# Experts: gate and up as one product of 512 columns, a slab holding four row blocks of both

## The chip, the cores and the metric

The kernel runs on one core of one Trainium2 chip. The metric is the device time of one execution in microseconds; of several runs the median is given. The profile is of one execution, taken by the hardware profiler; its span goes from the first to the last instruction of that execution.

## What is computed

Two transformer-like blocks in sequence on 256 tokens of width 1024, all in 32-bit floats. The change touches only the end of the second block, a mixture of experts with 4 groups of 4 experts, each expert 1024 -> 256 -> 1024:

```
def _hier_moe(h, w_r1, b_r1, w_r2, b_r2, w_gate, w_up, w_down):
    ...
    hid = jax.nn.silu(jnp.einsum('nd,edf->nef', hf, w_gate)) * jnp.einsum('nd,edf->nef', hf, w_up)
    hid = hid * combine[..., None].astype(hid.dtype)
    out = jnp.einsum('nef,efd->nd', hid, w_down)
```

A token goes to one group and to the best two of its experts; `combine` holds their weights and is zero for the others.

## The kernel before

**Precision.** Each weight matrix is split into a high and a low part, and each product is made of three matmuls: high x high, high x low, low x high. `high()` on ScalarE copies a slab into `w_hi` (L533), `low()` on VectorE subtracts it from the raw slab into `w_lo` (L540), and `product()` on TensorE issues the three matmuls (L561).

**Slabs.** All weights stream through a ring as slabs of 128 partitions x 8 x 256 values, 1 MB each, loaded by SyncE's queue (SP) in the order in which they are used. A load waits until the slab that had its place is used (`slab_used`, counted up by TensorE). In the experts stage ("moe") the ring has 8 raw places and `w_hi` 5, so the load of slab s waits for slab s - 8, and the high split of slab s for slab s - 5. `after(step, u)` on ScalarE and VectorE splits all slabs up to five places behind the one named.

**The experts stage.** The tokens are gathered by group into 128 slots each (`xgs`, and `xgo` for tokens that overflow a group), so there are 5 x 4 = 20 units u, each one expert on one set of slots. `MOE_ORDER` (L464 to L468) gives the order of the slabs, three in a unit: gate(u), down(u - 2), up(u). TensorE works in the loop at L2760: `tile_product("gate", u)` into bank 0 (256 columns), `tile_down(u - 2)` into two banks (512 columns each), `turn_hidden(u - 1)` (two transposes of the hidden values of the unit before, into bank 2), in units 4 to 8 two transposes of a one-hot matrix into bank 3, then `tile_product("up", u)` into bank 1. In unit 0 the combine weights are made ready between gate and up (L2767). After the last unit the results are scattered back to the tokens.

**The other engines, unit by unit.** ScalarE (loop at L1544): Silu of bank 0 into `silued` (L1551), high splits, `hidden_high(u - 1)` (the high part of the turned hidden values, L1534), in each fourth unit `result_high`, in units 4 to 8 the copy of the one-hot transpose (L1567). VectorE (loop at L2245): low splits, `hidden_low(u - 1)` (L2226), `gate_up(u)`, which multiplies `silued` by bank 1 into `hidden` (L2239), in each fourth unit `result_low`. Each engine works strictly in the order of its code, and an instruction that waits holds up all behind it.

Of the kernel before, what the change touches and what calls it, by code (L numbers as in the profile page):

```python
# [14 lines left out]
P = 128  # L15
# [115 lines left out]
def program(nc, dram, out, plan):  # L131
# [332 lines left out]
    MOE = SLAB["moe"]  # L464
    MOE_ORDER = []
    for u in range(NU):
        MOE_ORDER += [("gate", u)] + ([("down", u - 2)] if u >= 2 else []) + [("up", u)]
    MOE_ORDER += [("down", NU - 2), ("down", NU - 1)]  # L468
    MOE_SLAB = {step: MOE + i for i, step in enumerate(MOE_ORDER)}


    MORE_HI = 5
# [476 lines left out]
    @block.sync  # L949
    def _(sp):  # L950
        sp.dma_start(x[:, :, :], dram["x"][0].rearrange("(t p) d -> p t d", p=P)).then_inc(loads["x"], 16)

        def load_slab(s, src, **dims):
            if FREED_BY[s] is not None:
                sp.wait_ge(slab_used, FREED_BY[s] + 1)
            dst = RAWS[SLOT[s]]
            if dims:
                dst = dst.rearrange("p (n a) c -> p n (a c)", **dims)
            w = SW // len(src) if isinstance(src, list) else SW
            for a, part in enumerate(src) if isinstance(src, list) else [(0, src)]:  # L960
                sp.dma_start(dst[:, :, a * w:(a + 1) * w] if w < SW else dst, part).then_inc(slab_loaded[SLOT[s]], 16)

        def load_units(name, gate, up, down):
            n = UNITS[name][0]
            first = SLAB[name]
            load_slab(first, gate(0))
            load_slab(first + 1, up(0))
            for e in range(n):
                if e < n - 1:
                    load_slab(first + gate_at(name, e + 1), gate(e + 1))  # L970
                    load_slab(first + up_at(name, e + 1), up(e + 1))
                load_slab(first + down_at(name, e), down(e), n=2)

        load_slab(0, weights("w_in", C_MQ, SW))
        b_in = dram["b_in"][0]
        row_load(sp, "g_mix", vector_rows(dram["g_norm_mix"][0]))
        row_load(sp, "b_qk", vector_rows(b_in[C_MQ:C_MV]))
        row_load(sp, "b_nq", vector_rows(b_in[C_NQ:C_KV]))
        row_load(sp, "b_merge", vector_rows(b_in[C_MERGE:C_MERGE + 2 * D]))
        tile, at = ROW["b_kv"]  # L980
        sp.dma_start(rows[at:at + 3, tile, :], vector_rows(b_in[C_KV:C_KV + 3 * N_KV])).then_inc(loads["rows"], 16)
        sp.dma_start(rows[at + 3:at + 4, tile, :], vector_rows(b_in[C_KV + 4 * N_KV:C_KV + 5 * N_KV]))\
            .then_inc(loads["rows"], 16)
        row_load(sp, "conv", dram["conv_qk"][0].rearrange("j (n p) -> (j n) p", p=P))
        row_load(sp, "g_head", vector_rows(dram["g_mlstm_head"][0]))
        row_load(sp, "g_ffn", vector_rows(dram["g_norm_ffn"][0]))
        row_load(sp, "pe", dram["pe_cmp"][0].rearrange("j (n l) d -> (j n) (l d)", l=2))

        for name, matrix, c, n in STREAM:
            if name == "ffn":  # L990
                down = dram["w_down"][0].rearrange("(n p) d -> p n d", p=P)
                load_units(name, lambda e: weights("w_gate", e * SW, SW), lambda e: weights("w_up", e * SW, SW),
                           lambda e: down[:, 2 * e:2 * e + 2, :])
                continue
            if name == "moe":
                for step, u in MOE_ORDER:
                    e = u
                    if u >= NEXP:
                        if u == NEXP and step == "gate":
                            sp.wait_ge(*moe_vec.done("over_i"))  # L1000
                            group = sp.value_load(over_i[0:1, 0:1], min_val=0, max_val=NGRP - 1)
                        e = group * PERG + (u - NEXP)
                    matrix = dram["w_" + step + "_2"][0]
                    matrix = matrix[e:e + 1] if u < NEXP else matrix[bass.ds(e, 1)]
                    if step == "down":
                        load_slab(MOE_SLAB[step, u], matrix.rearrange("a (n p) d -> p (a n) d", p=P), n=2)
                    else:
                        load_slab(MOE_SLAB[step, u], matrix.rearrange("a (k p) f -> p (a k) f", p=P))
                continue
            for j in range(n):  # L1010
                if SLAB[name] + j:
                    load_slab(SLAB[name] + j, kv_weights(j) if name == "kv" else weights(matrix, c + j * SW, SW))
            if name == "kv":

                sp.wait_ge(loads["rev"], 16)

                sp.dma_start(dram["rev_copies"], spread(dram["rev"], (0, P), (1, REV))).then_inc(loads["copies"], 16)
                sp.wait_ge(loads["copies"], 16)
                src = bass.AP(tensor=dram["rev_copies"].tensor, offset=P - 1,
                              ap=[[REV - 1, P], [P * REV, NH], [1, T]])  # L1020
                sp.dma_start(strip[:, :, :], src).then_inc(loads["strip"], 16)
        for t in range(TT):
            for c in range(2):
                sp.wait_ge(*moe_vec.done("y", t, c))
                sp.dma_start(out.rearrange("z (t p) d -> p (z t) d", p=P)[:, t, c * 512:(c + 1) * 512],
                             x[:, t, c * 512:(c + 1) * 512]).then_inc(stored, 16)
        sp.wait_ge(stored, 16 * 2 * TT)
# [62 lines left out]
    def _(act):  # L1090
# [438 lines left out]
        def after(step, u):  # L1529
            high(act, min(MOE_SLAB[step, u] + 1 + MORE_HI, SLABS))  # L1530
# [12 lines left out]

        for u in range(NU):  # L1544
            g = u // PERG
            act.wait_ge(slab_used, MOE_SLAB["gate", u] + 1)
            if u == 0:
                act.wait_ge(*moe_vec.done("weigh_s"))
            if u >= 2:
                act.wait_ge(*moe_vec.done("h", u - 2))  # L1550
            act.activation(silued[u % 2][:, :], bank[0][:, 0:SW], ACT.Silu, scale=weigh_s[:, g, 0:1])\  # L1551
               .then_inc(*moe_act.did("silu", u))
            after("gate", u)
            if u:
                hidden_high(u - 1)
            if u >= 2:
                after("down", u - 2)
                if (u - 2) % PERG == PERG - 1:
# [6 lines left out]
            if 4 <= u < 4 + NT:  # L1565
                act.wait_ge(*moe_pe.done("onehotT", u - 4))
                act.activation(onehotT[:, u - 4, :], bank[3][:, 0:T], ACT.Copy).then_inc(*moe_act.did("onehotT", u - 4))  # L1567
            after("up", u)
        hidden_high(NU - 1)
        result_high(NGRP)  # L1570

# [2 lines left out]
    def _(vec):  # L1574
# [646 lines left out]
        def after(step, u):  # L2221
            low(vec, min(MOE_SLAB[step, u] + 1 + MORE_HI, SLABS))
# [11 lines left out]
                    .then_inc(*moe_vec.did("y_lo", g, c))  # L2234

        def gate_up(u):
            vec.wait_ge(slab_used, MOE_SLAB["up", u] + 1)
            vec.wait_ge(*moe_act.done("silu", u))
            stt_(hidden[u % 2][:, :], bank[1][:, 0:SW], weigh_u[:, u // PERG, u % PERG:u % PERG + 1],  # L2239
                 silued[u % 2][:, :], ALU.mult, ALU.mult).then_inc(*moe_vec.did("h", u))  # L2240

        gate_up(0)
        after("gate", 0)
        after("up", 0)
        for u in range(1, NU):  # L2245
            after("gate", u)
            hidden_low(u - 1)
            if u >= 2:
                after("down", u - 2)
            gate_up(u)  # L2250
            if u >= 2 and (u - 2) % PERG == PERG - 1:
                result_low((u - 2) // PERG)
            after("up", u)
            if u == 2:
                for k in range(KT):
                    vec.wait_ge(*moe_act.done("over", k | 3))
# [12 lines left out]
    def _(pe):  # L2269
# [440 lines left out]
                          onehot[:, t, NGRP, :].bitcast(F32), start=(t == 0), stop=(t == TT - 1), skip_group_check=True)  # L2710
        ins.then_inc(*moe_pe.did("gather_over"))

        def tile_product(step, u, dst):
            s = MOE_SLAB[step, u]
            slab_in(pe, s)
            g = u // PERG
            for k in range(KT):
                if u == 0 and step == "gate":
                    pe.wait_ge(*moe_vec.done("gather", k))
                ins = product(pe, dst, [([v[:, k, :] for v in slots_of(g)], [w[:, k, :] for w in w_parts(s)])],  # L2720
                              k == 0, k == KT - 1)
            ins.then_inc(slab_used, 1)

# [34 lines left out]
                        ins.then_inc(*moe_pe.did("scatter", t, c))  # L2758

        for u in range(NU):  # L2760
            pe.wait_ge(*(moe_act.done("silu", u - 1) if u else moe_vec.done("gather", 6)))
            tile_product("gate", u, bank[0][:, 0:SW])
            if u == 0:
                pe.wait_ge(*moe_vec.done("weigh_r"))
                for g in range(NT):
# [1 line left out]
                        ins = mm_(bank[3][:, 16 + g * NT:16 + (g + 1) * NT], onehot[:, t, g, :].bitcast(F32),  # L2767
                                  weigh_r[:, t, :], start=(t == 0), stop=(t == TT - 1), skip_group_check=True)
                ins.then_inc(*moe_pe.did("weigh"))
            if u >= 2:  # L2770
                tile_down(u - 2)
            if u:
                turn_hidden(u - 1)
            if 4 <= u < 4 + NT:
# [2 lines left out]
                for t in range(TT):  # L2777
                    ins = pe.transpose(bank[3][:, t * P:(t + 1) * P], onehot[:, t, g, :].bitcast(F32), ident[:, :])
                ins.then_inc(*moe_pe.did("onehotT", g))
            pe.wait_ge(*(moe_vec.done("h", u - 1) if u else moe_vec.done("gather", 5)))  # L2780
            tile_product("up", u, bank[1][:, 0:SW])
        tile_down(NU - 2)
        turn_hidden(NU - 1)
        scatter_groups(range(NGRP))
# [21 lines left out]
```

## Time and profile before

| | |
|---|---|
| median of 3 runs | 1094.87 us (1094.32 to 1096.66) |
| the profiled execution's own time | 1094.34 us |
| its span | 1093.0 us |
| mean granted TensorE clock | 0.977 |
| busy: TensorE, its weight loads, VectorE, ScalarE | 1045.9, 991.3, 673.2, 576.5 us |
| experts' loads, median from issue to landing: gate, up, down | 7.0, 7.0, 6.5 us |

Busy time says only that an engine had an instruction in flight; matmuls overlap, so the distance from one start to the next is what a product costs. A DMA share of 1 means that the 16 transfer engines were busy all the time; shares can pass 1, as packets overlap. The clock is given in parts of 2.4 GHz; its lower level, 1.2 GHz, is 0.50.

### The profile page before, as it was taken

How to read it: one execution, taken by the hardware profiler on the slowest of the kernel's cores; microseconds unless marked ns; L12 is line 12 of the kernel's file. 1: busy time of each engine (PE TensorE's matmuls, PEld its weight loads, DVE VectorE, ACT ScalarE, POOL GpSimd, SP SyncE). 2: the span in 40 equal slices, each digit the busy share in tenths (PEclk: the TensorE clock that was granted, in tenths of full speed). 3: DMA queues.
4: the chain of work that ended last, by engine and by line, in shares of the span. 5: the costliest groups of instructions: out<-in, count | busy, mean ns of one | idle time of the engine just before them, and what ended most of it. 6: DMA issues, size and time to landing. Idle time of an engine off the chain costs nothing.

```text
span 1093.0 us, 18476 instructions
## 1 busy us (share of the span) xinstructions
PE 1045.9 (96%) x7946; PEld 991.3 (91%) x7946; DVE 673.2 (62%) x891; ACT 576.5 (53%) x760; POOL 39.1 (4%) x49
## 2 busy tenths in 40 slices
PE   5988998998999999999999999999999989999998
PEld 5988997888999999899999997998999978999996
DVE  3853564564556554656475565746455668989992
ACT  4644364555343333465476543676334557777771
POOL 5001000000000000000010000100000000000000
PEclk9996998999999999999999999999999989999999
DMA  9683342345656665565553443554555928999981
GB/s 288 192 265 82 116 123 71 116 155 154 190 191 192 192 192 185 165 190 168 155 153 117 148 123 108 162 164 144 157 175 179 319 65 280 355 352 358 362 295 39
DMA packets 181039, 203.29 MB, mean 186 GB/s; under 512 B 10647, under 2 KB 171006, under 8 KB 180958
## 3 DMA queue, kind: packets, MB, share of 16 engines
q1 hardware_dynamic: 170672, 195.63, 55.8%
q10 hardware_dynamic: 8958, 3.57, 1.4%
q0 software_dynamic: 1328, 2.92, 0.9%
q8 instruction: 63, 1.03, 0.4%
q14 instruction: 18, 0.15, 0.0%
HBM read 200.51 MB, written 2.63 MB: 186 GB/s over the span
## 4 chain that ended last, share of the span: by engine, by line
PE 85%; DVE 5%; ACT 3%; DMA 3%; issue 2%; ACTq 1%; POOL 0%; SPq 0%; DVEq 0%; POOLq 0%
PE bank L561 71%; PE bank L664 1%; DVE w_lo L540 1%; PE bank L2319 1%; ACT w_hi L533 1%; DMA rev_copies<-rev_rows 1%; PE bank L712 1%; ACTq L1092 1%; PE bank L2701 1%; DMA ring<-in_w_in 1%; PE bank L2755 1%; PE bank L2408 1%; PE bank L702 1%; PE bank L2470 1%; PE bank L2425 1%
## 5 line engine op out<-in xcount | busy, mean ns | idle before, releaser
L540 DVE TENSOR_TENSOR w_lo<-ring,w_hi 128x2048 fp32r<-128x2048 f32 x182 | 416.6, 2293 | 246.6 <-ACT w_hi L533 246.2
L533 ACT ACTIVATE w_hi<-ring 128x2048 fp32r<-128x2048 f32 x182 | 348.3, 1915 | 158.2 <-PE bank L561 112.0
L561 PE MATMUL bank<-xT_hi,w_hi 128*128 128x256 f32 x896 | 256.8, 287 | 0.0
L561 PE MATMUL bank<-xT_lo,w_hi 128*128 128x256 f32 x896 | 253.6, 283 | 0.0
L561 PE MATMUL bank<-xT_hi,w_lo 128*128 128x256 f32 x896 | 253.5, 283 | 0.0
L561 PEld LDWEIGHTS bank<-xT_hi,w_hi 128*128 128x128 f32 x896 | 171.1, 191 | 3.5 <-issue 2.8
L561 PEld LDWEIGHTS bank<-xT_lo,w_hi 128*128 128x128 f32 x896 | 171.1, 191 | 0.8 <-issue 0.5
L561 PEld LDWEIGHTS bank<-xT_hi,w_lo 128*128 128x128 f32 x896 | 170.8, 191 | 0.0
L561 PE MATMUL bank<-w_hi,xT_hi 128*128 128x256 f32 x368 | 106.3, 289 | 3.2 <-DVE w_lo L540 3.2
L561 PE MATMUL bank<-w_lo,xT_hi 128*128 128x256 f32 x368 | 104.4, 284 | 0.0
L561 PE MATMUL bank<-w_hi,xT_lo 128*128 128x256 f32 x368 | 104.2, 283 | 0.0
L561 PEld LDWEIGHTS bank<-w_hi,xT_hi 128*128 128x128 f32 x368 | 71.0, 193 | 5.0 <-DVE w_lo L540 3.4
L561 PE MATMUL bank<-w_hi,xgs_hi 128*128 128x256 f32 x256 | 73.8, 288 | 0.0
L561 PE MATMUL bank<-w_lo,xgs_hi 128*128 128x256 f32 x256 | 72.4, 283 | 0.0
L561 PE MATMUL bank<-w_hi,xgs_lo 128*128 128x256 f32 x256 | 72.4, 283 | 0.0
L561 PEld LDWEIGHTS bank<-w_lo,xT_hi 128*128 128x128 f32 x368 | 70.9, 193 | 0.0
L561 PEld LDWEIGHTS bank<-w_hi,xT_lo 128*128 128x128 f32 x368 | 70.9, 193 | 0.0
L561 PEld LDWEIGHTS bank<-w_lo,xgs_hi 128*128 128x128 f32 x256 | 49.1, 192 | 0.0
L561 PEld LDWEIGHTS bank<-w_hi,xgs_lo 128*128 128x128 f32 x256 | 49.0, 191 | 0.0
L561 PEld LDWEIGHTS bank<-w_hi,xgs_hi 128*128 128x128 f32 x256 | 49.0, 191 | 0.0
L561 PE MATMUL bank<-w_hi,memT_hi 128*128 128x256 f32 x128 | 36.4, 284 | 1.8 <-DVE x L1889 1.8
L561 PE MATMUL bank<-w_hi,memT_lo 128*128 128x256 f32 x128 | 36.2, 283 | 0.0
(512 smaller groups left out, 1978.2 us busy)
## 6 DMA issues: line engine op xcount, KB each, us to landing
ring<-in_w_in SPq DMA_DIRECT2D x55, 1024.0 KB, 5.4
ring<-in_w_gate SPq DMA_DIRECT2D x31, 1024.0 KB, 6.5
ring<-in_w_up SPq DMA_DIRECT2D x31, 1024.0 KB, 6.4
ring<-in_w_down SPq DMA_DIRECT2D x31, 1024.0 KB, 5.8
ring<-in_w_out SPq DMA_DIRECT2D x8, 1024.0 KB, 5.1
ring<-in_w_mem_kv SPq DMA_DIRECT2D x8, 1024.0 KB, 5.8
ring<-in_w_branch SPq DMA_DIRECT2D x4, 1024.0 KB, 5.1
ring<-in_w_o_mem SPq DMA_DIRECT2D x4, 1024.0 KB, 5.7
```

The costliest lines, as they stand in the source:

```text
L533: act.activation(HIGHS[HI_SLOT[s]], RAWS[SLOT[s]], ACT.Copy).then_inc(w_hi_ready, 1)
L540: vec.tensor_tensor(LOWS[SLOT[s]], RAWS[SLOT[s]], HIGHS[HI_SLOT[s]].bitcast(F32), ALU.subtract).then_inc(w_lo_ready, 1)
L561: ins = pe.matmul(dst, a, b, start=(start and j + m == 0), stop=(stop and j == len(pairs) - 1 and m == 2), **kw)
L664: ins = pe.transpose(bank[4 + k // 2][:, at:at + P], src[:, t, k * P:(k + 1) * P], ident[:, :])
L702: ins = pe.matmul(dst, a, b, start=(i == 0), stop=(i == len(parts) - 1))
L712: ins = pe.matmul(dst, a, b, start=(i == 0), stop=(i == len(parts) - 1))
L1092: act.dma_start(dst, src).then_inc(loads[name], 16)
L2319: ins = mm_(bank[4][:, j * NG * NCMP:(j + 1) * NG * NCMP], w_cmp1[:, j, n, :], blk[:, j, n, :, :].rearrange("p g c -> p (g c)"), start=(n ...
L2408: ins = mm_(bank[4 + odd][:, i * K:(i + 1) * K], nqT[odd * ND:(odd + 1) * ND, h // 2, tt * P:(tt + 1) * P], kT[odd * ND:(odd + 1) * ND, br ...
L2425: ins = mm_(dst[odd], v_sw[:, kt, b, g * ND:(g + 1) * ND], aT[:, b, kt, 2 * odd:2 * odd + 2, :], start=False, stop=(b == 1 and kt == tt))
L2470: ins = pe.transpose(bank[6 + kt][:, i * P:(i + 1) * P], lg_nsa(u)[:, i, kt * P:(kt + 1) * P], ident[:, :])
L2701: ins = mm_(bank[GATHER_BANK[k]][:, :], v[:, t, k * P:(k + 1) * P], onehot[:, t, 0:NGRP, :].rearrange("p g s -> p (g s)"), start=(t == 0 a ...
```

## The change

A slab no longer holds all eight row blocks of gate or of up, but four row blocks of both, block by block side by side: `("first", u)` the first four, `("second", u)` the other four. Each is loaded by two transfers of 512 KB, one from each matrix, into every second 256 columns of the place. TensorE then multiplies a block of tokens by 512 columns, gate and up at once, into one whole bank, alternating between bank 0 and bank 1 by unit. The order of slabs becomes first(u), second(u), down(u - 2). Silu reads the left half of the bank and `gate_up` the right half, both after the second slab. The same number of slabs, bytes and multiplications remains.

```diff
--- before.py
+++ after.py
@@ -464,9 +464,12 @@
     MOE = SLAB["moe"]
     MOE_ORDER = []
     for u in range(NU):
-        MOE_ORDER += [("gate", u)] + ([("down", u - 2)] if u >= 2 else []) + [("up", u)]
+        MOE_ORDER += [("first", u), ("second", u)] + ([("down", u - 2)] if u >= 2 else [])
     MOE_ORDER += [("down", NU - 2), ("down", NU - 1)]
     MOE_SLAB = {step: MOE + i for i, step in enumerate(MOE_ORDER)}
+    for (step, u), slab in MOE_SLAB.items():
+        if step != "down":
+            LOADS[slab] = 2
 
 
     MORE_HI = 5
@@ -996,16 +999,24 @@
                 for step, u in MOE_ORDER:
                     e = u
                     if u >= NEXP:
-                        if u == NEXP and step == "gate":
+                        if (step, u) == ("first", NEXP):
                             sp.wait_ge(*moe_vec.done("over_i"))
                             group = sp.value_load(over_i[0:1, 0:1], min_val=0, max_val=NGRP - 1)
                         e = group * PERG + (u - NEXP)
-                    matrix = dram["w_" + step + "_2"][0]
-                    matrix = matrix[e:e + 1] if u < NEXP else matrix[bass.ds(e, 1)]
+                    slab = MOE_SLAB[step, u]
+
+                    def expert(matrix):
+                        return dram[matrix][0][e:e + 1] if u < NEXP else dram[matrix][0][bass.ds(e, 1)]
+
                     if step == "down":
-                        load_slab(MOE_SLAB[step, u], matrix.rearrange("a (n p) d -> p (a n) d", p=P), n=2)
-                    else:
-                        load_slab(MOE_SLAB[step, u], matrix.rearrange("a (k p) f -> p (a k) f", p=P))
+                        load_slab(slab, expert("w_down_2").rearrange("a (n p) d -> p (a n) d", p=P), n=2)
+                        continue
+                    sp.wait_ge(slab_used, FREED_BY[slab] + 1)
+                    k = KT // 2 if step == "second" else 0
+                    for a, matrix in enumerate(("w_gate_2", "w_up_2")):
+                        sp.dma_start(RAWS[SLOT[slab]][:, a::2, :],
+                                     expert(matrix).rearrange("a (k p) f -> p (a k) f", p=P)[:, k:k + KT // 2, :])\
+                          .then_inc(slab_loaded[SLOT[slab]], 16)
                 continue
             for j in range(n):
                 if SLAB[name] + j:
@@ -1543,16 +1554,17 @@
 
         for u in range(NU):
             g = u // PERG
-            act.wait_ge(slab_used, MOE_SLAB["gate", u] + 1)
+            if u:
+                hidden_high(u - 1)
+            after("first", u)
+            act.wait_ge(slab_used, MOE_SLAB["second", u] + 1)
             if u == 0:
                 act.wait_ge(*moe_vec.done("weigh_s"))
             if u >= 2:
                 act.wait_ge(*moe_vec.done("h", u - 2))
-            act.activation(silued[u % 2][:, :], bank[0][:, 0:SW], ACT.Silu, scale=weigh_s[:, g, 0:1])\
+            act.activation(silued[u % 2][:, :], bank[u % 2][:, 0:SW], ACT.Silu, scale=weigh_s[:, g, 0:1])\
                .then_inc(*moe_act.did("silu", u))
-            after("gate", u)
-            if u:
-                hidden_high(u - 1)
+            after("second", u)
             if u >= 2:
                 after("down", u - 2)
                 if (u - 2) % PERG == PERG - 1:
@@ -1565,7 +1577,6 @@
             if 4 <= u < 4 + NT:
                 act.wait_ge(*moe_pe.done("onehotT", u - 4))
                 act.activation(onehotT[:, u - 4, :], bank[3][:, 0:T], ACT.Copy).then_inc(*moe_act.did("onehotT", u - 4))
-            after("up", u)
         hidden_high(NU - 1)
         result_high(NGRP)
 
@@ -2234,23 +2245,22 @@
                     .then_inc(*moe_vec.did("y_lo", g, c))
 
         def gate_up(u):
-            vec.wait_ge(slab_used, MOE_SLAB["up", u] + 1)
             vec.wait_ge(*moe_act.done("silu", u))
-            stt_(hidden[u % 2][:, :], bank[1][:, 0:SW], weigh_u[:, u // PERG, u % PERG:u % PERG + 1],
+            stt_(hidden[u % 2][:, :], bank[u % 2][:, SW:2 * SW], weigh_u[:, u // PERG, u % PERG:u % PERG + 1],
                  silued[u % 2][:, :], ALU.mult, ALU.mult).then_inc(*moe_vec.did("h", u))
 
+        after("first", 0)
         gate_up(0)
-        after("gate", 0)
-        after("up", 0)
+        after("second", 0)
         for u in range(1, NU):
-            after("gate", u)
             hidden_low(u - 1)
+            after("first", u)
+            gate_up(u)
+            after("second", u)
             if u >= 2:
                 after("down", u - 2)
-            gate_up(u)
-            if u >= 2 and (u - 2) % PERG == PERG - 1:
-                result_low((u - 2) // PERG)
-            after("up", u)
+                if (u - 2) % PERG == PERG - 1:
+                    result_low((u - 2) // PERG)
             if u == 2:
                 for k in range(KT):
                     vec.wait_ge(*moe_act.done("over", k | 3))
@@ -2710,14 +2720,16 @@
                           onehot[:, t, NGRP, :].bitcast(F32), start=(t == 0), stop=(t == TT - 1), skip_group_check=True)
         ins.then_inc(*moe_pe.did("gather_over"))
 
-        def tile_product(step, u, dst):
+        def tile_product(step, u):
+
             s = MOE_SLAB[step, u]
             slab_in(pe, s)
-            g = u // PERG
-            for k in range(KT):
-                if u == 0 and step == "gate":
+            w = [v.rearrange("p (k a) f -> p k (a f)", a=2) for v in w_parts(s)]
+            for i in range(KT // 2):
+                k = i + (KT // 2 if step == "second" else 0)
+                if u == 0:
                     pe.wait_ge(*moe_vec.done("gather", k))
-                ins = product(pe, dst, [([v[:, k, :] for v in slots_of(g)], [w[:, k, :] for w in w_parts(s)])],
+                ins = product(pe, bank[u % 2][:, :], [([v[:, k, :] for v in slots_of(u // PERG)], [v[:, i, :] for v in w])],
                               k == 0, k == KT - 1)
             ins.then_inc(slab_used, 1)
 
@@ -2758,8 +2770,8 @@
                         ins.then_inc(*moe_pe.did("scatter", t, c))
 
         for u in range(NU):
-            pe.wait_ge(*(moe_act.done("silu", u - 1) if u else moe_vec.done("gather", 6)))
-            tile_product("gate", u, bank[0][:, 0:SW])
+            pe.wait_ge(*(moe_vec.done("h", u - 2) if u >= 2 else moe_vec.done("gather", 5 if u else 6)))
+            tile_product("first", u)
             if u == 0:
                 pe.wait_ge(*moe_vec.done("weigh_r"))
                 for g in range(NT):
@@ -2767,8 +2779,6 @@
                         ins = mm_(bank[3][:, 16 + g * NT:16 + (g + 1) * NT], onehot[:, t, g, :].bitcast(F32),
                                   weigh_r[:, t, :], start=(t == 0), stop=(t == TT - 1), skip_group_check=True)
                 ins.then_inc(*moe_pe.did("weigh"))
-            if u >= 2:
-                tile_down(u - 2)
             if u:
                 turn_hidden(u - 1)
             if 4 <= u < 4 + NT:
@@ -2777,8 +2787,9 @@
                 for t in range(TT):
                     ins = pe.transpose(bank[3][:, t * P:(t + 1) * P], onehot[:, t, g, :].bitcast(F32), ident[:, :])
                 ins.then_inc(*moe_pe.did("onehotT", g))
-            pe.wait_ge(*(moe_vec.done("h", u - 1) if u else moe_vec.done("gather", 5)))
-            tile_product("up", u, bank[1][:, 0:SW])
+            tile_product("second", u)
+            if u >= 2:
+                tile_down(u - 2)
         tile_down(NU - 2)
         turn_hidden(NU - 1)
         scatter_groups(range(NGRP))
```

On VectorE the order of the queue at the start of the stage is different. Before, from the last instruction of the routing on (`w_lo` is a low split, `hidden` is `gate_up`, `turned_lo` is `hidden_low`):

```order
L2218 CAST over_i<-over_g 128x1 [waits second_vec]
L540 TENSOR_TENSOR w_lo<-ring,w_hi 128x2048 [waits w_hi_ready]
L2239 SCALAR_TENSOR_TENSOR hidden<-bank,weigh_u,silued 128x256 [waits moe_act,slab_used]
L540 TENSOR_TENSOR w_lo<-ring,w_hi 128x2048 [waits w_hi_ready] x4
L2226 TENSOR_TENSOR turned_lo<-bank,turned_hi 128x256 [waits moe_act]
L2239 SCALAR_TENSOR_TENSOR hidden<-bank,weigh_u,silued 128x256 [waits moe_act,slab_used]
```

And now, from the same instruction on:

```order
L2229 CAST over_i<-over_g 128x1 [waits second_vec]
L543 TENSOR_TENSOR w_lo<-ring,w_hi 128x2048 [waits w_hi_ready] x3
L2249 SCALAR_TENSOR_TENSOR hidden<-bank,weigh_u,silued 128x256 [waits moe_act]
L543 TENSOR_TENSOR w_lo<-ring,w_hi 128x2048 [waits w_hi_ready]
L2237 TENSOR_TENSOR turned_lo<-bank,turned_hi 128x256 [waits moe_act]
L543 TENSOR_TENSOR w_lo<-ring,w_hi 128x2048 [waits w_hi_ready]
L2249 SCALAR_TENSOR_TENSOR hidden<-bank,weigh_u,silued 128x256 [waits moe_act]
```

The hidden values of unit 0 stood behind one low split and stand behind three now; those of unit 1 stood behind four more and a `turned_lo`, and stand behind two more and a `turned_lo` now.

On SyncE the loads of the stage begin like this before (each line is a transfer, the shape is that of its destination):

```order
L961 DMA ring<-in_w_gate 128x8x256 [waits slab_used]
L961 DMA ring<-in_w_up 128x8x256 [waits slab_used]
L961 DMA ring<-in_w_gate 128x8x256 [waits slab_used]
L961 DMA ring<-in_w_up 128x8x256 [waits slab_used]
L961 DMA ring<-in_w_gate 128x8x256 [waits slab_used]
L961 DMA ring<-in_w_down 128x2x1024 [waits slab_used]
```

And now, for the third unit and the first down slab:

```order
L1017 DMA ring<-in_w_gate 128x4x256 [waits slab_used]
L1017 DMA ring<-in_w_up 128x4x256
L1017 DMA ring<-in_w_gate 128x4x256 [waits slab_used]
L1017 DMA ring<-in_w_up 128x4x256
L964 DMA ring<-in_w_down 128x2x1024 [waits slab_used]
```

A slab of gate and up is two transfers behind one wait, and the down slab of a unit follows both of its slabs instead of standing between them.

## Rows read from the trace of the kernel before

**Rows 1.** Page, busy time: engine, us, share of the span, instructions.

```profile
PE 1045.9 (96%) x7946; PEld 991.3 (91%) x7946; DVE 673.2 (62%) x891; ACT 576.5 (53%) x760; POOL 39.1 (4%) x49
```

**Rows 2.** Chain of waits, 988 to 1010 us: start, us, what.

```profile
991.33 0.22 PE bank L2728 x2
991.55 8.51 PE bank L561 x60
```

**Rows 3.** Timeline of TensorE, gate product of unit 5: start, us, instruction.

```profile
941.78 0.28 PE L561 MATMUL bank<-w_hi,xgs_hi 128*128 128x256 f32 x1
...
943.82 0.28 PE L561 MATMUL bank<-w_hi,xgs_lo 128*128 128x256 f32 x1
```

**Rows 4.** Busy us in a window: PE, PEld, DVE, ACT, POOL; clock, DMA share, GB/s.

```profile
982.00:1052.00 70.00, 70.00 (x498) 65.63 (x497) 62.75 (x44) 53.00 (x45) 0.00 (x0) 1.00 1.05 361
```

**Rows 5.** Timeline of SyncE's queue, two gate loads a unit apart.

```profile
1017.72 0.41 SPq L961 DMA_DIRECT2D ring<-in_w_gate  x1
...
1026.43 0.38 SPq L961 DMA_DIRECT2D ring<-in_w_gate  x1
```

**Rows 6.** Transfers, the same two loads: count, size, us from issue to landing.

```profile
ring<-in_w_gate SPq DMA_DIRECT2D x1, 1024.0 KB, 7.3
...
ring<-in_w_gate SPq DMA_DIRECT2D x1, 1024.0 KB, 7.2
```

**Rows 7.** Timeline of TensorE, products of the gather.

```profile
894.63 0.40 PE L2701 MATMUL bank<-xT_hi,x_lo 128*128 128x512 f32 x1
...
895.10 0.40 PE L2701 MATMUL bank<-xT_hi,x_lo 128*128 128x512 f32 x1
```

**Rows 8.** Timeline of VectorE at the start of the stage.

```profile
905.54 2.28 DVE L540 TENSOR_TENSOR w_lo<-ring,w_hi 128x2048 fp32r<-128x2048 f32 x1
907.74 0.48 DVE L2239 SCALAR_TENSOR_TENSOR hidden<-bank,weigh_u,silued 128x256 f32<-128x256 f32 x1
```

**Rows 9.** Timeline of TensorE, start of up(0), then the first down product.

```profile
904.47 0.37 PE L561 MATMUL bank<-w_hi,xgs_hi 128*128 128x256 f32 x1
...
916.16 0.28 PE L561 MATMUL bank<-w_hi,xgs_lo 128*128 128x256 f32 x1
917.46 0.47 PE L561 MATMUL bank<-w_hi,turned_hi 128*128 128x512 f32 x1 [1.02 <-DVE w_lo L540]
```

**Rows 10.** Timeline of ScalarE in unit 5; between them two result copies.

```profile
947.39 1.91 ACT L533 ACTIVATE w_hi<-ring 128x2048 fp32r<-128x2048 f32 x1
...
950.15 0.40 ACT L1567 ACTIVATE xT_lo<-bank 128x256 fp32r<-128x256 f32 x1
```

**Rows 11.** Transfers on SyncE's queue: all w_in loads; then the kv slab's halves.

```profile
ring<-in_w_in SPq DMA_DIRECT2D x55, 1024.0 KB, 5.4
...
46.10 0.99 SPq L961 DMA_DIRECT2D ring<-in_w_in  x2
...
DMA to landing us min/median/max: 4.1/4.7/5.4
```

**Rows 12.** Timeline of TensorE, first products after two gaps, with the idle time.

```profile
81.17 0.58 PE L561 MATMUL bank<-w_hi,xT_hi 128*128 128x256 f32 x1 [3.20 <-DVE w_lo L540]
...
464.87 0.39 PE L561 MATMUL bank<-w_hi,memT_hi 128*128 128x256 f32 x1 [1.77 <-DVE x L1889]
```

**Rows 13.** The view of rows 4, behind these two gaps.

```profile
81.00:83.00 2.00, 1.83 (x8) 1.84 (x9) 0.11 (x1) 0.00 (x0) 0.00 (x0) 0.51 1.09 349
83.00:85.00 2.00, 2.00 (x14) 2.00 (x13) 0.00 (x0) 1.39 (x1) 0.00 (x0) 0.64 1.13 284
...
464.00:466.00 2.00, 1.13 (x9) 1.13 (x10) 0.82 (x2) 2.00 (x3) 0.00 (x0) 1.00 0.63 156
```

## The prediction

> **What bounds the kernel now.** I read the page first: TensorE is busy 96% of the span [rows 1], so the question is only what stands between its instructions in the experts stage, from about 899 us to the end. The chain of waits there is TensorE's own: per unit one piece of 60 products, 8.51 us, and one of two transposes, 0.22 us, 8.73 us together [rows 2]. The timeline inside a piece shows what it holds: a 256-column product starts every 0.120 us (17 steps from 941.78 to 943.82) [rows 3]. A unit has 48 of them (gate and up, 24 each) and 12 down products of 512 columns, so one of those takes (8.51 - 48 x 0.120)/12 = 0.229 us. Next I asked how near the others are. Over 982 to 1052 us VectorE is busy 62.75 of 70 us, ScalarE 53.00, and the transfer engines show a share of 1.05 at 361 GB/s [rows 4]. Nothing but TensorE is waited for, yet VectorE and the transfers have little to spare. For the transfers I took two loads a unit apart, issue plus landing [rows 5, 6]: the gates issued at 1017.72 and 1026.43 land at 1025.0 and 1033.6. The loads between were issued before the one ahead of them had landed, so the distance is what three loads cost a full queue: 8.6 us a unit, 2.9 a load, against TensorE's 8.73.
>
> **The change part by part.**
>
> *Products.* In a unit 48 products of 256 columns become 24 of 512. The new form (stationary tokens, moving weights, 512 columns, one whole bank) is that of the down products beside it, so I price it with their 0.229 us: 24 x 0.229 = 5.50 instead of 48 x 0.120 = 5.76, 0.26 us less per unit. The unit becomes 36 x 0.229 + 0.22 = 8.47 us. The first slab of unit 0 gains nothing, since TensorE then waits for the combine weights as before; that leaves 19.5 units: -5.1 us. The other bound for a 512-column product is the gather, 0.235 us (894.63 to 895.10, two steps) [rows 7]: a pair would save 0.005 us and the 468 pairs 2.3 us. I take the down row, which is the same form in the same stretch, among the same VectorE and transfer work. The Trainium skill (TensorE: Matmul & The Clock Gate, Back-to-back issue gap) puts 262 cycles to 256 columns and 518 to 512: 109 and 216 ns at 2.4 GHz, which would save 2.5 ns a pair and 1.2 us in all. The trace does not agree with either figure (120 and 229 ns).
>
> *VectorE's order at the start.* At unit 0 the low splits of slabs 4 and 5 now stand ahead of `gate_up(0)`. VectorE starts slab 3 at 905.54 and gave hidden(0) at 907.74, one split later; a split thus takes 2.20 us of its queue [rows 8]. Three splits put hidden(0) at 905.54 + 3 x 2.20 = 912.14, and its 0.48 us end at 912.6. Silu(0) needs the second slab of unit 0, which TensorE starts at 904.47 [rows 9] and ends at 907.2, so it is long done, and slab 5's high part, now split before Silu, is too. TensorE follows with the first slab of unit 1 (slab 2, ready), ends it at 904.47 + 24 x 0.229 = 910.0, and then has `turn_hidden(0)`, which waits for hidden(0): 2.6 us lost. Behind that wait stands all of TensorE's queue, and ScalarE's `hidden_high(0)` with the high splits behind it.
>
> *The stall that goes.* Now the first down product waits for its low split: the product ahead starts at 916.16, the next could start at 916.28 and starts at 917.46 [rows 9]. Afterwards that slab is slab 6, split right behind hidden(0), at 912.6 + 2.2 = 914.8, and wanted at about 921.4: -1.2 us. What is late next? hidden(1) stands two splits, one `turned_lo` and itself behind hidden(0): 912.6 + 5.2 = 917.8, wanted one transpose and two slabs after 912.6, at 918.3. It is just in time; from there VectorE needs 3 x 2.20 + 0.8 = 7.4 us a unit (8.6 in each fourth, with a result) against 8.47 and catches up.
>
> *Bank 3.* The one-hot transposes of unit 6 wait for ScalarE's copy of those of unit 5. In unit 5 ScalarE has a high split, two result copies and that copy in a row, 947.39 to 950.55, 3.2 us [rows 10], which now begin 0.2 us after the down product ends, while TensorE comes to the transposes 2.75 + 0.22 us after it: +0.4 us, once. Without a result in the unit ScalarE needs about 1 us less, and nothing waits.
>
> *Silu and hidden in the steady units.* Both products now end together, and `turn_hidden(u)` comes a down and a first slab later, 5.5 us, in which Silu, a low split and hidden take about 3.2. Cost: nothing, with VectorE's margin of 1.1 us a unit as cover. The second bank lets the next first slab start without waiting for Silu, as it must now.
>
> *Transfers.* Bytes, rows of 1 KB and the count of slabs stay; 40 more transfers are issued, each 0.4 us of SP's queue, 2 more in a unit of 8.47 us. The queue needs 8.6 us a unit and TensorE now asks for one each 8.47: it falls behind 0.13 a unit, 2.2 us over 17 units. A load is issued when the slab eight places ahead is freed, and ScalarE wants it three slabs later, 8.5 us; it lands in 7.2 to 7.3 now [rows 6]. That leaves 1.3 us, and some 3 us more before hidden is late for its transpose (ScalarE's split 1.8, VectorE's 2.2 and hidden 0.4 follow the freed first slab, and three pieces of 2.75 us pass until the transpose; I keep 3 of the 3.8 for queues). So 2.2 us are covered. If a slab in two transfers costs the queue x more, 34 slabs fall behind 34x further: x up to (4.3 - 2.2)/34 = 0.06 us is hidden, and each further 0.1 us costs 3.4 us. The trace bounds x: below by 0 (no row suggests that half a transfer is quicker); above by a load's latency that does not scale with its size, 5.4 us median for a load against the 2.9 that it costs a full queue, 2.5 us [rows 11]. The nearest row is the kv slab, the one that is loaded in two halves today: its second half is issued 0.4 us after the first and lands 5.4 us after its own issue [rows 11], as long as a whole load takes alone, though its rows are half as long. Nothing is left there for the split; I take x below 0.06.
>
> **Sum**, against the profiled execution's own 1094.34 us (span 1093.0): -5.1 + 2.6 - 1.2 + 0.4 = -3.3, 1091.0. The median of the runs stands 0.5 above that execution, so I say 1091.5.
>
> **The rivals.**
>
> *The halves cost more (slower).* The place is the SP queue's transfers, the price 3.4 us for each 0.1 us by which x passes 0.06. At 0.16 the gain is gone, from 0.22 on the kernel is slower by more than 0.2%; x = 0.25 gives -3.3 + 6.5 = +3.2, 1098. For it: the queue has no slack of its own (8.6 against 8.47). Against: the kv row. The Trainium skill (DMA: Bandwidth & Descriptors, Bandwidth) speaks for it: transfers of at least 1 MiB are its rule, and these would be half that; no run here shows two such halves in a full queue.
>
> *TensorE's clock falls in the new gap.* TensorE idles about 2.5 us at 910. After 1.8 us of idling, at 463, its clock stayed at 1.00 of 2.4 GHz; after 3.2 us, at 78, it was 0.51 in 81:83 and 0.64 in 83:85, half for most of that [rows 12, 13]. The new gap lies between. Loss as there: 2 x 0.49 + 2 x 0.36 = 1.7 us; 1093.2.
>
> *The pair saves less.* At the gather's 0.235 us the sum is -2.3 + 2.6 - 1.2 + 0.4 = -0.5, no change that can be measured: 1094.4. Against it stand all the down products. By the skill's cycles, above, it would be -1.2 + 1.8 = +0.6.
>
> *The change gives its full gain.* If something hides the 2.6 us (ScalarE or VectorE earlier at the start than I read), -5.9 us: 1089.
>
> **How the numbers follow.** Forecast 0.45 (1090.3 to 1092.6); halves dearer 0.22; clock 0.18; pair saves less 0.10; full gain 0.05. A measurement of this kernel can tell about 0.2%, 2.2 us. Faster by more: forecast and full gain, 0.50. Slower by more: the dearer halves from x = 0.22 on, with what two rivals together may do, 0.17. Between: the clock, the smaller pair gain and the milder halves, 0.33. For the range I leave out about one in ten on each side: down to the full gain, 1089, and up to x = 0.2, 1097.
>
> **What would show it.** Right: products of 512 columns at 0.229 us, units of about 8.5 us, one wait of TensorE for hidden(0) of about 2.6 us and none for a low split at the first down, landings that grow to 9 or 10 us with no wait behind them. Wrong: a unit that stays at 8.6 us or more with TensorE waiting for `w_lo` or hidden late in the stage (the transfers bind), a granted clock of 0.5 after 910, or a second wait in units 1 to 3.

## The result and the profile after

The changed kernel takes 1092.31 us (median of 8 runs, 1090.3 to 1093.9); the kernel before, run beside it, 1095.13. The ratio is 0.9971 [0.9959, 0.9983]; a second comparison, in the experiments, gave 0.9974 [0.9959, 0.9988]. The change is worth about 0.3%, 3 us. The profiled execution took 1090.3 us, span 1089.0.

The page's busy times, which answer to [rows 1]:

```profile
PE 1040.8 (96%) x7466; PEld 966.3 (89%) x7466; DVE 672.5 (62%) x891; ACT 576.7 (53%) x760; POOL 39.1 (4%) x49
```

There are 480 instructions fewer on TensorE, and its share is the same. The chain of waits, as [rows 2]:

```profile
996.15 8.20 PE bank L564 x36
1004.35 0.22 PE bank L2740 x2
```

A unit is one piece of 36 products of 512 columns and the two transposes: 8.42 us against 8.73. A product takes 8.20 / 36 = 0.228 us. The window in the middle of the stage, as [rows 4], and TensorE's waits from 898 to 1060 us (who waited for whom; us in total, times, longest):

```profile
982.00:1052.00 70.00, 70.00 (x318) 57.68 (x317) 64.73 (x46) 55.31 (x46) 0.00 (x0) 1.00 1.07 367
```

```profile
PE bank L2740 <- DVE hidden L2249: 1.1, 1, 1.1
PE bank L2779 <- DVE weigh_r L2221: 0.4, 1, 0.4
PE bank L2788 <- ACT xT_lo L1579: 0.4, 1, 0.4
```

Three waits are all. The first is the one for hidden(0), the third the one for the one-hot copy; the wait of the first down product [rows 9] is gone, and none for a low split or for hidden comes later. At the start VectorE does three splits and then hidden(0), where [rows 8] had one split, and TensorE follows at 912.55:

```profile
905.41 6.69 DVE L543 TENSOR_TENSOR w_lo<-ring,w_hi 128x2048 fp32r<-128x2048 f32 x3
912.02 0.48 DVE L2249 SCALAR_TENSOR_TENSOR hidden<-bank,weigh_u,silued 128x256 f32<-128x256 f32 x1
```

The wait was 1.1 us and not the 2.6 forecast because TensorE came to it late. Its clock was at half just before (columns as in [rows 4]):

```profile
904.00:906.00 2.00, 2.00 (x7) 1.71 (x7) 1.34 (x6) 1.21 (x1) 0.00 (x0) 0.50 1.03 342
906.00:908.00 2.00, 2.00 (x7) 1.59 (x7) 2.00 (x2) 0.07 (x1) 0.00 (x0) 0.67 0.38 126
```

Transfers: two loads of `w_down`, ten units apart (issued at 961.9 and 1046.5), with their time to landing.

```profile
L964 SPq DMA_DIRECT2D ring<-in_w_down x1: 368/368/368, 961.9 to 961.9; - x1
...
DMA to landing us min/median/max: 8.5/8.5/8.5
...
L964 SPq DMA_DIRECT2D ring<-in_w_down x1: 1059/1059/1059, 1046.5 to 1046.5; - x1
...
DMA to landing us min/median/max: 9.6/9.6/9.6
```

They land at 970.4 and 1056.1: 85.7 us for 30 slabs, 8.57 a unit. Landing grows by 0.11 us a unit, and nobody waits.

### The profile page after: what moved, and what is told of

It is laid out like the page before. It is cut to its first block, busy times and chain, and to the rows that moved or that the text cites. A ratio compares the mean times of both kernels' runs of the same rounds, so it can differ in the third digit from the quotient of the medians.

```text
span 1089.0 us, 17529 instructions
## 1 busy us (share of the span) xinstructions
PE 1040.8 (96%) x7466; PEld 966.3 (89%) x7466; DVE 672.5 (62%) x891; ACT 576.7 (53%) x760; POOL 39.1 (4%) x49
## 4 chain that ended last, share of the span: by engine, by line
PE 83%; DVE 5%; DMA 5%; ACT 4%; issue 2%; SPq 1%; ACTq 0%; POOL 0%; DVEq 0%
PE bank L564 70%; DMA ring<-in_w_in 3%; ACT w_hi L536 2%; DVE w_lo L543 1%; PE bank L2329 1%; DMA rev_copies<-rev_rows 1%; PE bank L667 1%; PE bank L715 1%; PE bank L2711 1%; PE bank L2767 1%; PE bank L2418 1%; PE bank L705 1%; PE bank L2435 1%; PE bank L2480 1%; DMA ring<-in_w_mem_kv 1%
## 5 line engine op out<-in xcount | busy, mean ns | idle before, releaser
L564 PE MATMUL bank<-w_hi,xgs_hi 128*128 128x512 f32 x128 | 52.1, 407 | 0.0
L564 PE MATMUL bank<-w_hi,xgs_lo 128*128 128x512 f32 x128 | 50.5, 395 | 0.0
L564 PE MATMUL bank<-w_lo,xgs_hi 128*128 128x512 f32 x128 | 50.4, 393 | 0.0
L564 PE MATMUL bank<-w_lo,memT_hi 128*128 128x256 f32 x128 | 36.2, 283 | 0.0
L564 PE MATMUL bank<-w_hi,h_lo 128*128 128x512 f32 x88 | 34.4, 391 | 0.0
L564 PE MATMUL bank<-w_lo,h_hi 128*128 128x512 f32 x88 | 34.4, 391 | 0.0
```

What stands on the lines that cost most here:

```text
L564: ins = pe.matmul(dst, a, b, start=(start and j + m == 0), stop=(stop and j == len(pairs) - 1 and m == 2), **kw)
```

## The experiments

The profiles differ by up to 3 us in what happens before the stage (the stretches below begin between 901.14 and 904.05 us), so beside the ratios I compare a stretch of each profile: from the start of the combine weights' 20 small products to the end of the span. Each row is one execution; where two profiles have the same picture of the clock and the same waits, their stretches agree within 0.1 us (190.8 twice, 187.1 twice, 184.7 twice).

| kernel | stretch, us | length | clock below 1.00 | wait for hidden(0) |
|---|---|---|---|---|
| before | 902.21 to 1093.0 | 190.8 | no | none |
| before, again | 901.78 to 1094.0 | 192.2 | 904 to 908 | none |
| changed | 901.88 to 1089.0 | 187.1 | 904 to 908 | 1.1 |
| changed, again | 903.50 to 1092.0 | 188.5 | 914 to 920 | 2.5 |
| two products of 256 | 903.78 to 1097.4 | 193.6 | 914 to 920 | 2.2 |
| halves, old order | 901.14 to 1091.9 | 190.8 | no | none |
| quarters | 903.79 to 1090.9 | 187.1 | 905 to 910 | 1.1 |
| hidden(0) behind four splits | 903.79 to 1095.6 | 191.8 | 914 to 923 | 4.7 |
| one bank | 904.05 to 1102.4 | 198.3 | 912 to 920, 925 to 930 | 5.2 |
| hidden(0) behind two splits | 903.65 to 1088.3 | 184.7 | no | 0.3 |
| the same, again | 902.40 to 1087.1 | 184.7 | no | 0.3 |
| both waits out | 901.60 to 1089.1 | 187.5 | 902 to 911 | none |
| split in the gap | 903.65 to 1087.3 | 183.7 | no | none |

**Two products of 256 columns again.** Everything else is as in the changed kernel. In this kernel the gate product lacks its first row block; the instructions and their sizes are what is timed.

```diff
-                ins = product(pe, bank[u % 2][:, :], [([...], [v[:, i, :] for v in w])], ...
+                for a in range(2):
+                    ins = product(pe, bank[u % 2][:, a * SW:(a + 1) * SW],
+                                  [([...], [v[:, i, a * SW:(a + 1) * SW] for v in w])], ...
```

> The changed kernel with its slabs, its two transfers a slab and its orders, but each product of 512 columns issued again as two of 256, left and right half of the same bank. Theory (the gain is the pair's: 0.120 x 2 against 0.228 us): a unit becomes 48 x 0.120 + 12 x 0.228 + 0.22 = 8.72 us instead of 8.42, 0.30 x 19.5 = 5.9 us lost, 1098.2 us, ratio to the kernel before 1.003; slower than before, since the wait for hidden(0) stays. Rival (the gain comes from the new order of the slabs or the second bank, not from the columns): as the changed kernel, 0.997.

Ratio 1.0015 [1.000, 1.003], 1098.34 us against 1095.45. Its chain of waits:

```profile
993.36 8.49 PE bank L564 x60
1001.85 0.22 PE bank L2742 x2
```

8.71 us a unit, 0.29 more than the changed kernel. The gain is the pair's, and the rival of 0.997 is out. All else that changed loses about 3 us (193.6 against 190.8): there is a wait of 2.2 us, and a fall of the clock behind it, in place of the old wait of 1.0.

**The changed kernel once more**, unaltered.

> The changed kernel once more, unaltered. Theory (in its first profile TensorE's clock fell at 904 to 907 beside the combine weights' products, before the wait for hidden(0); where it doesn't, TensorE is earlier at that wait): either the same picture, with a wait of 1.1 us, or granted clock 1.00 at 904 to 908 and a wait of 2.2 to 2.6 us, and then a fall of the clock behind it as in the run with two products of 256 (2.2 us idle, then 0.213 us a 256-column step from 915.7 to 918.9), 1.3 to 1.5 us slower than the first profile from the combine weights' products to the end (187.1 us there). Rival (the fall at 904 belongs to this kernel): the same picture each time. Ratio 0.996 to 0.998 in both.

Ratio 0.9974 [0.9959, 0.9988]. TensorE at the wait, and windows behind it:

```profile
913.96 0.44 PE L2740 MATMUL bank<-ident,hidden 128*128 128x128 f32 x2 [2.48 <-DVE hidden L2249]
...
916.05 0.63 PE L564 MATMUL bank<-w_hi,xgs_hi 128*128 128x512 f32 x1
916.47 0.63 PE L564 MATMUL bank<-w_lo,xgs_hi 128*128 128x512 f32 x1
```

```profile
914.00:916.00 2.00, 2.00 (x8) 1.66 (x9) 2.00 (x1) 1.56 (x2) 0.00 (x0) 0.78 1.09 379
916.00:918.00 2.00, 2.00 (x6) 1.57 (x5) 1.79 (x3) 0.62 (x1) 0.00 (x0) 0.50 0.19 59
918.00:920.00 2.00, 2.00 (x9) 1.58 (x9) 1.43 (x2) 1.22 (x2) 0.00 (x0) 0.87 0.17 11
```

The second picture it is: clock 1.00 at 904 to 908, a wait of 2.48 us, and the fall behind it, products at 0.42 instead of 0.23. From the first transposes to the second, two slabs, it takes 7.37 us here (913.96 to 921.33) and 5.78 in the first profile (912.55 to 918.33): 1.6 us lost to the clock. The stretch is 1.4 us longer.

**The kernel before once more**, unaltered.

> The kernel before once more, unaltered, for its granted clock between 900 and 922. Theory (it has no wait of over 1.1 us there): 1.00 throughout, as in its first profile, 190.8 us from the combine weights' products to the end. Rival (the clock falls at 904 to 907 in some executions whatever the kernel): 0.5 for some 3 us in that stretch, and about 1.5 us more.

The theory fell, the rival holds:

```profile
904.00:906.00 2.00, 2.00 (x10) 2.00 (x11) 1.47 (x6) 1.33 (x2) 0.00 (x0) 0.50 0.87 356
906.00:908.00 2.00, 2.00 (x14) 2.00 (x13) 1.57 (x1) 2.00 (x2) 0.00 (x0) 0.68 0.00 0
```

In the first profile of the kernel before the clock held there:

```profile
904.00:906.00 2.00, 2.00 (x19) 2.00 (x19) 1.22 (x6) 1.09 (x1) 0.00 (x0) 1.00 1.02 418
```

So the clock falls at 904 in some executions of either kernel. It costs the kernel before its full 1.4 us (192.2 against 190.8). In the changed kernel it delays the transposes of hidden(0) by 0.2 us only (10.67 us after the start of the stretch instead of 10.46, as the 20 small products take 2.62 us instead of 2.41), since VectorE is what TensorE waits for there.

**Halves in the old order** (the kernel before, each gate and up slab in two transfers of four row blocks).

```diff
-                        load_slab(MOE_SLAB[step, u], matrix.rearrange("a (k p) f -> p (a k) f", p=P))
+                        for k in (0, KT // 2):
+                            sp.dma_start(RAWS[SLOT[slab]][:, k:k + KT // 2, :], ...[:, k:k + KT // 2, :])...
```

> The kernel before, each gate and up slab loaded by two transfers of four row blocks (512 KB) instead of one of 1 MB; all else as before. Theory (a slab in two transfers costs the full queue less than 0.06 us more): as the kernel before, 0.999 to 1.001, landings of whole slabs grow by less than 1 us over the stage. Rival (halves are dearer): the queue needs 8.6 us of a unit's 8.73, so from 0.065 us a slab on it falls behind; at 0.25 us 0.37 a unit, 6 us over 17 units, of which about 4 are covered: 1.002; at 0.5 us 1.009, with TensorE waiting for low splits late in the stage.

Ratio 0.9986 [0.9974, 0.9999] and a stretch of 190.8 us, as before. Nothing shows that halves are dearer, though this order hides up to 0.065 us a slab by the estimate above; a gain below the bound of 0.2% is not told apart from none.

**Quarters** (the changed kernel, each gate and up slab in four transfers of 256 KB).

```diff
-            LOADS[slab] = 2
+            LOADS[slab] = 4
...
+                    for i in (0, 2):
...
+                            sp.dma_start(RAWS[SLOT[slab]][:, 2 * i + a:2 * i + 4:2, :], ...[:, k + i:k + i + 2, :])...
```

> The changed kernel with each gate and up slab loaded by four transfers of 256 KB (two row blocks of one matrix each). Theory (the queue is paid by rows and bytes, not by transfers; SyncE's 10 issues of about 0.45 us fit into 8.42 us): as the changed kernel, 0.997, landings of w_down grow by 0.1 us a unit as there. Rival (each further transfer costs the queue 0.1 us or more): 4 more transfers a unit put it 0.4 us a unit further behind, 6.8 us over 17 units, of which about 2 are covered: 1.001 or more, with waits for low splits late in the stage.

Ratio 0.9956 [0.9938, 0.9975], the stretch 187.1 us, that of the changed kernel's first profile, with the same fall of the clock and the same wait of 1.1. Two landings of `w_down`, ten units apart:

```profile
L964 SPq DMA_DIRECT2D ring<-in_w_down x1: 368/368/368, 963.8 to 963.8; - x1
...
DMA to landing us min/median/max: 7.6/7.6/7.6
...
L964 SPq DMA_DIRECT2D ring<-in_w_down x1: 501/501/501, 1048.4 to 1048.4; - x1
...
DMA to landing us min/median/max: 8.8/8.8/8.8
```

They land at 971.4 and 1057.2: 85.8 us, 8.58 a unit, where halves took 8.57 and whole slabs 8.6 [rows 5, 6]. Over one, two and four transfers a slab, the number of transfers isn't what the queue charges for.

**hidden(0) behind four splits** (slab 6 too).

```diff
-        after("first", 0)
-        gate_up(0)
         after("second", 0)
+        gate_up(0)
```

> The changed kernel with hidden(0) behind one split more (slabs 3, 4, 5 and 6). Theory (each split ahead of hidden(0) is paid one for one, 2.2 us): the wait becomes 3.3 us (4.8 if the clock stays up at 904 to 907), 187.1 + 2.2 = 189.3 us from the combine weights' products to the end, ratio 0.999. Rival that adds to it (the clock falls behind the longer wait): granted clock 0.5 for 2 to 4 us behind it, 1.5 us more, 190.8 us, ratio 1.000 to 1.001. Rival (the wait is given back later, since slab 6 is split already): less than 1 us more than the changed kernel.

Ratio 1.0003 [0.9988, 1.0018].

```profile
PE bank L2739 <- DVE hidden L2249: 4.7, 1, 4.7
```

The wait grew from 2.5 to 4.7, 2.2 for the split. The clock fell before the wait was over (0.84 in 914 to 916, TensorE starts again at 916.46) and stayed down until 922: 3.3 us more than the changed kernel's second profile, 1.1 of it clock. The rival that the wait is given back later is out.

**One bank** (gate and up of all units in bank 0).

```diff
...
-            pe.wait_ge(*(moe_vec.done("h", u - 2) if u >= 2 else moe_vec.done("gather", 5 if u else 6)))
+            pe.wait_ge(*(moe_vec.done("h", u - 1) if u else moe_vec.done("gather", 6)))
```

> The changed kernel with gate and up of all units in bank 0, so that first(u) waits for hidden(u-1). Theory (in the steady units hidden is there long before, as down(u-3) of 2.75 us stands between): nothing from unit 3 on; at the start first(1) now stands behind the wait for hidden(0) instead of ahead of it, 2.75 us, and first(2) waits about 1 us for hidden(1), with no down between: 3.7 us more, 1096, ratio 1.001, and up to 1.5 us more where the clock falls in that longer wait. Rival (the second bank is worth something in each unit, 0.1 us or more): 1098 or more, with a wait for hidden in each unit.

Ratio 1.0076 [1.0055, 1.0098], 1102.91 us: dearer than the theory's 1096, and without the wait in each unit that the rival needs. TensorE's waits for hidden up to 1060 us:

```profile
914.52 0.79 PE L564 MATMUL bank<-w_hi,xgs_hi 128*128 128x512 f32 x1 [5.20 <-DVE hidden L2249]
...
924.88 0.50 PE L564 MATMUL bank<-w_hi,xgs_hi 128*128 128x512 f32 x1 [2.23 <-DVE hidden L2249]
...
944.55 0.50 PE L564 MATMUL bank<-w_hi,xgs_hi 128*128 128x512 f32 x1 [0.97 <-DVE hidden L2249]
```

First(1) lost the 2.7 us more that the theory had, first(2) and first(4) 3.2 where it had 1, and the clock fell twice, before the first wait was over (0.58 in 912 to 914) and behind the second. Later units are 8.42 us long, as the theory says, but each fourth, where VectorE has a result as well, takes 0.3 more.

**hidden(0) behind two splits.** On VectorE slabs 3, 4, hidden(0), 5, `turned_lo`, 6, hidden(1).

```diff
-        after("first", 0)
+        low(vec, MOE + MORE_HI)
         gate_up(0)
-        after("second", 0)
+        after("first", 0)
         for u in range(1, NU):
             hidden_low(u - 1)
-            after("first", u)
+            after(*(("first", u) if u > 1 else ("second", 0)))
             gate_up(u)
```

> The changed kernel with VectorE's order at the start altered: hidden(0) behind the splits of slabs 3 and 4 (not 3, 4 and 5), hidden(1) behind slabs 5 and 6 and the low part of the turned hidden(0), slabs 7 and 8 after it. Theory (hidden(0) in VectorE's queue is the only thing TensorE waits for at the start): hidden(0) starts near 909.8 instead of 912.0, TensorE's wait of 1.1 us goes and, if the clock stays up at 904 to 907, a wait of 2.6 becomes 0.4: 1.1 to 2.2 us less than the changed kernel, 1090.1 to 1091.2, ratio 0.995 to 0.996. Rival (the wait only moves to hidden(1) or to the split of slab 5 or 6): 0.997, with a new wait of about 1 us before 925.

Ratio 0.9933 [0.9912, 0.9954], a larger gain than the 0.995 to 0.996 expected.

> The run with hidden(0) behind two splits once more, unaltered. Theory (its ratio of 0.993 is the changed kernel's less 2.1 to 2.5 us, the wait of 2.5 us or its stand-in, a fall of the clock): 0.994 to 0.996, 184.6 us from the combine weights' products to the end at a clock of 1.00 there, 186 with a fall at 904 to 907, which now costs what it takes, since TensorE has no wait left to hide it. Rival (it was a favourable set of runs): 0.997.

Again: 0.9927 [0.9913, 0.9942], 1087.66 us, below the 0.994 to 0.996 expected, though the stretch is the 184.6 expected within 0.1. The wait for hidden(0) is 0.3 us, the clock stays at 1.00, and no other wait appeared: 3.8 us less than the changed kernel's second profile, 2.2 of wait and 1.6 of clock.

**Both waits out**: hidden(0) right behind slab 3, and on ScalarE the one-hot copy ahead of Silu.

> The changed kernel with both of the waits it brought taken out: on VectorE hidden(0) directly behind the split of slab 3, then slabs 4 and 5, turned_lo, hidden(1), slabs 6 to 8; on ScalarE the copy of the one-hot transpose ahead of Silu instead of behind the result copies. Theory: no wait of TensorE of over 0.2 us between the combine weights and the scatter, 0.26 + 0.4 us less than the run with hidden(0) behind two splits (184.65 us from the combine weights' products to the end): 184.0, ratio 0.993 to 0.994, about 1088. Rival (another wait takes their place: Silu(0) holds VectorE up and slab 4 or 5 is late): as that run or slower, 0.994 or more, with a wait for w_lo at first(2) or second(2).

Ratio 0.9947 [0.9929, 0.9964], and the stretch missed its 184.0 us by 3.5. A wait of 0.5 for hidden(3) took the place of the first, and the clock was at half from 903 to 910, with 14 products at 0.43 instead of 0.23 us: 2.8 us, and 0.35 in the small products. No wait was left to hide it.

**Split in the gap.** As with two splits, but slab 3 is split while VectorE waits for the combine weights' products; the one-hot copy stands ahead of Silu.

```diff
+        low(vec, MOE + HI + 1)
         vec.wait_ge(*moe_pe.done("weigh"))
...
-        low(vec, MOE + HI + 1)
```

> As the run with hidden(0) behind two splits, but slab 3 is split in the 2.7 us in which VectorE waits for the combine weights' products, and the one-hot copy stands ahead of Silu. Theory: hidden(0) at about 908 instead of 911.4, no wait of TensorE in units 0 to 9, 0.26 + 0.4 us less: 184.0 us from the combine weights' products to the end with the clock at 1.00, ratio 0.993 to 0.995. Rival (the split in the gap delays the combine weights: VectorE is late for weigh_s, Silu(0) follows later): 184.6 or more, with a wait for hidden(0) again.

Ratio 0.9926 [0.9911, 0.9941], 1087.33 us. TensorE's only wait from 898 to 1060 us is that of the kernel before:

```profile
PE bank L2779 <- DVE weigh_r L2221: 0.4, 1, 0.4
```

VectorE got the split for nothing:

```profile
903.51 2.28 DVE L543 TENSOR_TENSOR w_lo<-ring,w_hi 128x2048 fp32r<-128x2048 f32 x1
906.08 0.18 DVE L2224 COPY weigh_s<-bank 128x25 f32<-128x25 f32 x1 [0.29 <-PE bank L2779]
```

This version beats both kernels. Its stretch is 183.7 us, 1.0 less than with two splits, but the ratios of the two (0.9926 and 0.9927) are not told apart. **Combine weights later**, behind second(0), was tried on top of it:

> As the run before this one, but the combine weights' 20 small products stand behind second(0) instead of between first(0) and second(0), and slabs 3 and 4 are split ahead of weigh_s. Theory: the wait of 0.4 us for the routing goes (it is done when second(0) ends), hidden(0) starts near 909.3, TensorE is ready for it at 909.4: 0.1 to 0.4 us less than that run, no wait of over 0.3 us. Rival (Silu's table is loaded only after weigh_s, so Silu(0), hidden(0) and the wait come 1 us or more later): equal or slower, with a wait for hidden(0) of about 1 us. For the clock: if it falls beside the small products as at 904 to 907 in the changed kernel's first profile, the fall shows behind them here too, 2.7 us later.

Ratio 0.9924 [0.9909, 0.9940], 1087.16 us: no wait at all before 1060 us, but a fall of the clock at 907 to 911. It is level with the version above; the gain of 0.1 to 0.4 us that was expected is too small to be seen.

## Why the prediction came near, and where it was off

1091.5 was forecast and 1092.3 measured, but in no profile did the likeliest case happen as it was told.

- **Products: right in kind, mis-sized.** The sum had 0.26 us a unit, 5.1 in all. It is 8.73 - 8.42 = 0.31, and 0.29 by undoing it on the same slabs: 5.7 to 6.0 us. The term was the difference of two prices rounded to 0.001 us, 11 ns a pair, and 24 pairs a unit multiply the rounding; these runs show 0.31 / 24 = 13 ns. What in a pair costs them, no run tells. The cycles of the Trainium skill (TensorE: Matmul & The Clock Gate, Back-to-back issue gap) give, as an estimate, 2.5 ns a pair; the runs do not agree.
- **The wait for hidden(0): right.** 2.6 predicted, 2.48 where the clock stayed up at 904. TensorE's transposes came at 912.55, as the queue of three splits gives.
- **The clock: a rival (0.18) that came true in part.** After 2.5 us of idling it fell as the rival has it, 1.6 us against 1.7. Where it had fallen at 904 already, it did not fall again behind the 1.1 us wait. So the change gains 190.8 - 188.5 = 2.3 us where the clock holds at 904 in both kernels, and 192.2 - 187.1 = 5.1 where it falls in both; the medians differ by 2.7 to 2.8. The forecast had -3.3 with no clock in it: the products' 0.9 more and the clock's 1.6 less in part of the executions nearly cancel, so that the total came this near is in part luck.
- **The old wait and the one-hot copy: right.** 1.0 went (1.2 said), 0.4 came. hidden(1) was ready at 917.94 and wanted at 918.33, as just in time as said.
- **Sums.** No clock: -6.0 + 2.5 - 1.0 + 0.4 = -4.1. With 1.6 of clock -2.5, measured -2.3. With the fall at 904 in both, -6.0 + 1.1 - 0.9 + 0.4 = -5.4, measured -5.1.
- **Transfers: right.** 8.57 us a unit for 8.6, a backlog growing by 0.11 for 0.13, landings of 9.6 us for 9 to 10. Halves and quarters cost nothing that shows. The Trainium skill (DMA: Bandwidth & Descriptors, Bandwidth) asks for batches of at least 1 MiB; in this full queue a unit took 8.57 us with transfers of 512 KB and 8.58 with 256 KB, so the rule does not bind here.

## What to carry to other kernels

Joining two matmuls of 256 columns into one of 512 saved 13 ns each time, which is worth having where TensorE is the bound; but read a price that is multiplied by hundreds from a long piece of the chain, not from single steps. When an order changes, walk the in-order queue of the engine behind TensorE at the stage's first unit: here three splits ahead of one small instruction ate 2.5 us, its echo in the clock 1.6, and moving that instruction gave both back. Work that a waiting engine can do in its wait can be free: the split in the gap ended 0.3 us before what VectorE was waiting for.

## What the runs showed of the hardware beyond that

Gaps of 2.2 to 2.5 us on TensorE were followed by half clock over 3 to 4 us, some 1.4 to 1.6 us lost, where the kernel before shows 1.8 us without a fall [rows 12, 13]; a gap of 1.1 us was not followed by one. In the gaps of 4.7 and 5.2 us the clock fell before the gap was over. The clock also fell beside 20 small products of 5 columns, in the same program in one execution and not in the next (190.8 and 192.2 us), so two profiles of a kernel can differ by 1.4 us, half of the 2.8 us that they are to show. What decides it there stays open.
